# Last dense block: where the second opening unit's bank wait and one weight split stand

### What does this kernel compute?

```python
        x = x + merged @ w_out[layer]

        h2 = rms_norm(x, g_ffn[layer])
        x = x + (jax.nn.silu(h2 @ w_gate[layer]) * (h2 @ w_up[layer])) @ w_down[layer]
    return x
```

### What does the change do?

In `begin_plain` TensorE no longer waits for the banks of both units before its first product: each unit's wait (`ps_free` at its pair's number less 3) stands in front of that unit's first product. On VectorE one `lo(w)` moves from ahead of `plain_first(0)` to behind the row scales' diagonal, just ahead of `groups`, which begins with the next `lo`.

```diff
                 opened = []
                 for _ in range(2):
-                    bank = pair(w)
+                    p, bank = w.next_pair()
                     u, h = w.next_unit()
-                    opened.append((bank, u, *(a[:, h, :].rearrange("p (k n) -> p k n", k=KT) for a in (whi, wlo))))
+                    opened.append((p, bank, u, *(a[:, h, :].rearrange("p (k n) -> p k n", k=KT) for a in (whi, wlo))))
                 for q in range(2):
                     input_half(q)
-                    for x, (bank, u, wh, wl) in enumerate(opened):
+                    for x, (p, bank, u, wh, wl) in enumerate(opened):
                         if q == 0:
+                            pe.wait_ge(ps_free, p - 3)
                             pe.wait_ge(w_lo, u + 1)
...
             residual(w, 0, out_unit + 3, s=x_part)
-            lo(w)
             plain_first(0)
             plain_low(0)
             dve.sem_inc(ps_free, 2)
...
             ins.then_inc(scales_set, 1)
+            lo(w)
             counts["half"] += 1
             groups(w, rs, 7, out_ready, last=True)
```

### Where does the old version spend its time?

The page is one execution under the profiler, slowest core; times in us unless marked ns, Lnnn a source line. Parts: engine busy times, 40 slices in busy tenths (PEclk is TensorE's granted clock), DMA queues, the critical chain, the costliest instruction groups (busy, mean ns, idle before and its releaser), DMA issues.

```text
span 1412.7 us, 20571 instructions
## 1 busy us (share of the span) xinstructions
PE 1376.9 (97%) x8062; PEld 1167.5 (83%) x8062; DVE 1140.3 (81%) x1300; ACT 785.8 (56%) x856; POOL 6.5 (0%) x9
## 2 busy tenths in 40 slices
PE   5998999999999999999999999999999999999999
PEld 4987898998997877788788788787887788788887
DVE  3799997878898778989989988988886777676664
ACT  2655443335463747668767768676675443454442
POOL 0000000000000000000000000000000000000000
PEclk9999999999999999999999999999999999999999
DMA  9976699987554557999999999965554334456643
GB/s 355 355 285 223 225 350 330 323 288 250 187 174 135 173 187 257 348 345 313 346 345 312 342 349 343 332 235 179 179 178 150 118 117 164 145 174 219 196 158 112
DMA packets 200467, 345.89 MB, mean 245 GB/s; under 512 B 10592, under 2 KB 89024, under 8 KB 196288
## 3 DMA queue, kind: packets, MB, share of 16 engines
q1 hardware_dynamic: 193392, 338.71, 69.9%
q10 hardware_dynamic: 6992, 6.02, 1.4%
HBM read 343.66 MB, written 1.05 MB: 244 GB/s over the span
## 4 chain that ended last, share of the span: by engine, by line
PE 78%; DVE 12%; issue 4%; ACT 3%; DMA 2%; ACTq 0%; DVEq 0%
PE ps L1504 20%; PE ps L1506 19%; PE ps L1505 19%; PE ps L1572 5%; DVE wlo L2506 5%; PE ps L1574 3%; ACT whi L695 2%; DMA raw<-in_m_w_in 1%; PE ps L2066 1%; PE ps L2309 1%; DVE Z L3000 1%; PE ps L2349 1%; DVE acc L2521 1%; PE ps L1620 1%; DMA X<-in_x 1%
## 5 line engine op out<-in xcount | busy, mean ns | idle before, releaser
L695 ACT ACTIVATE whi<-raw 128x2048 fp32r<-128x2048 f32 (+2 forms) x195 | 357.7, 1835 | 226.8 <-PE ps L1506 186.6
L2506 DVE TENSOR_TENSOR wlo<-raw,whi 128x2048 fp32r<-128x2048 f32 (+2 forms) x195 | 425.1, 2190 | 67.3 <-ACT whi L695 59.7
L1504 PE MATMUL ps<-whi,AHL 128*128 128x512 f32 (+1 forms) x816 | 321.2, 394 | 7.0 <-DVE wlo L2506 4.2
L1505 PE MATMUL ps<-wlo,AHL 128*128 128x512 f32 (+1 forms) x816 | 312.1, 383 | 0.0
L1506 PE MATMUL ps<-whi,AHL 128*128 128x512 f32 (+1 forms) x816 | 312.1, 382 | 0.0
L1504 PEld LDWEIGHTS ps<-whi,AHL 128*128 128x128 f32 x816 | 153.7, 188 | 46.0 <-DVE wlo L2506 12.4
L1506 PEld LDWEIGHTS ps<-whi,AHL 128*128 128x128 f32 x816 | 153.6, 188 | 28.0
L1505 PEld LDWEIGHTS ps<-wlo,AHL 128*128 128x128 f32 x816 | 153.7, 188 | 24.7
L1504 PE MATMUL ps<-whi,HH 128*128 128x512 f32 x432 | 171.5, 397 | 1.1 <-DVE HL L3592 0.6
L1506 PE MATMUL ps<-whi,HL 128*128 128x512 f32 x432 | 168.4, 390 | 0.0
L1505 PE MATMUL ps<-wlo,HH 128*128 128x512 f32 x432 | 168.3, 390 | 0.0
(11 more groups left out here) (428 smaller groups left out, 1902.2 us busy)
## 6 DMA issues: line engine op xcount, KB each, us to landing
raw<-in_w_in SPq DMA_DIRECT2D x26, 1024.0 KB, 5.1
raw<-in_ada_w SPq DMA_DIRECT2D x25, 1024.0 KB, 6.3
raw<-in_moe_w_up SPq DMA_DIRECT2D x24, 1024.0 KB, 7.1
raw<-in_h_w_in SPq DMA_DIRECT2D x16, 1024.0 KB, 5.6
raw<-in_moe_w_gate SPq DMA_DIRECT2D x16, 1024.0 KB, 7.2
raw<-in_moe_w_down SPq DMA_DIRECT2D x16, 1024.0 KB, 6.2
acc<-in_moe_w_down SPq DMA_DIRECT2D x16, 1024.0 KB, 7.2
Z<-in_ada_w SPq DMA_DIRECT2D x14, 1024.0 KB, 7.1
```

The costliest lines, as they stand in the source:

```text
L695: act.activation(whi[:, h, 0:n], w.at[s][:, 0:n], ACT.Copy).then_inc(w_hi, 1)
L1504: pe.matmul(o, sh, mh, start=first, stop=False)
L1505: pe.matmul(o, sh, ml, start=False, stop=False)
L2506: dve.tensor_tensor(wlo[:, h, 0:n], w.at[s][:, 0:n], whi[:, h, 0:n].bitcast(fp), ALU.subtract)\
```

### How fast was the old version?

| | us |
|---|---|
| median of 3 runs (1416.54 to 1417.97) | 1417.22 |
| profiled execution | 1414.53 |
| its span | 1412.7 |
| PE busy | 1376.9 (97%) |
| DVE busy | 1140.3 (81%) |
| ACT busy | 785.8 (56%) |

### What did the forecast say?

It took TensorE to bound the kernel, with one 2.1 us wait before the last dense block's opening. A 2.0 us gain and 5.9 us of new idle were summed to +3.8 us: 1421.0 us, range 1419.4 to 1423.5.

### Faster or slower?

About level: a run takes 0.30% more time than it did.

| | before | after |
|---|---|---|
| median of 16 runs, us | 1416.11 (1414.26 to 1417.97) | 1420.36 (1418.59 to 1421.52) |
| profiled execution, us | 1414.53 | 1420.32 |
| its span, us | 1412.7 | 1418.5 |

The ratio is 1.0030, 95% interval 1.0023 to 1.0037: the change makes the kernel 4.25 us slower.

A forecast was written before the change was run, and what follows sets the result against it.

The forecast's parts named there:

- Which unit the split serves: The split at 1217.98 is the second opening unit's, not a third's; were it not needed until 1236.8, 1415.3 us.
- The earlier start: TensorE's opening of the last dense block starts right behind the output product, about 1222.35, a gain of 2.0 us.
- VectorE's chain: From first opening product to VectorE's second feature part 2.54 us, from there to the end of the next split 6.92 us.
- The second unit: The second opening unit's first product on TensorE starts at 1231.9 instead of 1228.07, 3.8 us later.
- The sum as written: Opening of the last dense block: -2.0 us gained plus 5.9 us of TensorE idle, written as +3.8 us.
- Nothing behind the first unit fills the idle: TensorE idles about 5.9 us in the opening, since the first unit's second half stands behind the second in its queue.
- Nothing later gives it back: After the opening, no later work recovers the idle, and the third unit's split ends ahead of its need.
- The clock: Behind the new idle a lower granted clock might come for some microseconds on top, raising only the range's upper end.

### Why was the prediction right?

The prediction was 3.8 us slower (1421.0 us, range 1419.4 to 1423.5); measured were 4.25 us (1420.36 against 1416.11 us). Its 1421.0 stood on an earlier median of before, 1417.22, so its time was 0.6 us too high while its difference was 0.45 us too small. The main cause is the one it named: the split that was moved makes the low part of the second opening unit, not of the third. TensorE needs that low part in the middle of the opening, and it now came out of VectorE behind the input's second half, the row scales and the diagonal. TensorE stood idle for 5.7 us in front of the unit's first product. With the split alone moved the kernel was 6.3 us slower; with the bank wait alone moved it was 3.0 us faster.

Step by step:

- Which unit the split serves. Read from the code: the high and low parts are made two units ahead of a group, and VectorE's group code counts its first unit from there. The trace after bears it out, as TensorE's wait for wlo stands at the second unit, while the third unit's split ended at 1234.09, 8.6 us ahead of its first product at 1242.65. The sign of the outcome hangs on this: with that split left at its old place and only the bank wait moved, there was no wait at the second unit and the kernel was faster.
- The earlier start. Forecast 1222.35, measured 1222.40: 1.94 us gained.
- VectorE's chain. Forecast 2.54 us from the opening's first product to the second feature part, and 6.92 us from there to the end of the split; measured 2.56 and 6.92. The chain was read from the trace of before and only shifted, which is why it held so closely. With the split put one step up that chain, ahead of the row scales, the wait fell from 5.7 to 3.7 us.
- The second unit. Forecast 3.8 us later at 1231.9, measured 3.96 us later at 1232.03. The sum as written, 2.0 us gained and 5.9 us of new idle, gives 3.9 and not 3.8; its own start times give an idle of 5.8. Measured were 1.94 and 5.72 us. These add to 3.78; the other 0.18 us are the overlap of products, as in the unbroken row of before the second unit's first product starts 0.16 us ahead of the end of the product in front of it (1227.95 plus 0.28 against 1228.07).
- Nothing behind the first unit fills the idle. The first unit's second half had its input at 1227.53 (1225.87 plus 1.66) and stood behind the second unit in TensorE's queue. It was ready for the last 4.5 us of the idle, up to 1232.03, and its own first product came only at 1236.66. The Trainium skill, page PSUM — Partial Sum Buffer, section Engine vs sequencer instructions, has it that TensorE's products start and complete in program order; the trace agrees, with these 4.5 us.
- Nothing later gives it back. From the third unit's first product to the last product of the program both traces have 172.3 us.
- The clock, the step that was incomplete. The prediction allowed for a low granted clock behind the new idle, as an addition at the upper end, and its sum put it at nothing. It came: 0.51 of full speed from 1232 to 1236, the 1.2 GHz level, the pairs of products 0.64 us apart instead of 0.35, and 1.85 us more from the second unit to the third (10.62 against 8.77). With the idle filled by 12 idle products the loss fell from 4.25 to 2.3 us though the second unit started no earlier. What was missed is that the kernel before pays for its own idle of 2.1 us too: a second trace of it shows the same low clock there and 1.63 us more to the third unit. So the low clock was no addition but largely an exchange. That the forecast of 3.8 us came so near although it priced neither stretch is luck: the two nearly cancel.

Which of the two traces of before stands for its median can be read from all the traces together. From the second set of transposes of the merged features to the third unit the kernel before took 35.62 us in its first trace and 37.25 us in its second, the one with the low clock. Against the second, the traces give the measured times:

| kernel | stretch, us | less 37.25 | less 35.62 | measured |
|---|---|---|---|---|
| the whole change | 41.36 | +4.1 | +5.7 | +4.25 |
| only the bank wait moved | 34.34 | -2.9 | -1.3 | -3.0 |
| only the split moved | 43.71 | +6.5 | +8.1 | +6.3 |
| the change, split ahead of the row scales | 40.04 | +2.8 | +4.4 | +2.9 |
| the change, its idle filled | 39.60 | +2.4 | +4.0 | +2.3 |
| before, its idle filled | 35.62 | -1.6 | 0.0 | -1.1 |

The first five rows come out within 0.2 us with the low clock in the kernel before, and miss by 1.5 to 1.8 us without it. Each rests on one trace, but five of five agree: the median execution of before had the low clock, and the 5.8 us between the first two traces overstate the effect because the first trace of before was one without.

Open: in what share of the executions of before the clock falls. Its 2.1 us filled made it 1.1 us faster, ratio 0.9992 with an interval from 0.9983 to 1.0000, less than the 1.6 us that a fall in every execution would give, though the interval does not rule that out. The bank wait moved alone gained 3.0 us, of which 1.3 are in the stretch against the first trace of before; the other 1.7 fit the low clock which its shorter idle (0.65 us) avoids. The mean granted clock of its 11 executions was 0.9976 against 0.9960 in the 27 of before made with it, which over 1412 us is an estimate of 2.3 us and points the same way; no second trace of that kernel was taken.

### What carries over to other kernels?

When work that is named after a unit moves, count the units from the code's own lead and look up in the trace which product waits for it; whether the split was the second unit's or the third's decided the sign here. A producer's work may move behind other work only up to the moment at which the consumer's queue reaches it, and a queue that runs in order also holds back whatever is ready behind the stop. Before a difference of two single traces is taken as the effect, hold it against the medians: idle time of TensorE can bring a low clock in one execution and not in the next.

### What was not expected of the hardware?

An idle of 2.08 us of TensorE, in the same program at the same place, was followed by full-speed products in one trace (0.35 us for a pair) and by half-speed ones in another (0.64 us for a pair, for about 3.5 us, at a granted clock of 0.50). After idles of 3.7 and 5.6 to 5.7 us the clock was low, 0.50 to 0.51, in each of the three traces that have one. The low stretch was not longer behind the longer idle: 5.3 us behind 3.7, 3.9 behind 5.7 in the whole change, 5.9 behind 5.6 with the split alone moved. The Trainium skill, page TensorE: Matmul & The Clock Gate, part 1, tells of a clock at 1.2 or 2.4 GHz by how busy the engine has been, and of a count of slow products that varies between runs of one kernel; the traces agree on both, with the numbers above.
